# Another order of work in the first four units of a streaming encoder layer, and its input-embedding weights loaded as bf16 by GpSimd

## The diff under test

It alters the program order of units 0 to 3 on all engines, and the way of w_ple.
- SyncE loads tile 4 (sample rows) ahead of the pooling weights, the counts and the caches, and tile 8 ahead of the first gate weights.
- TensorE does the second B projection of unit 0 before the transposes of tile 4; transposes of tiles 5 and 6 move to later places in unit 2; in units 1 to 3 the first projection waits for its weights two row blocks at a time.
- ScalarE and VectorE interleave sample work, weight conversions and norms in another order.
- GpSimd issues w_out's transfers after the powers of tiles 7 to 9 and unit 2's products, where they stood ahead of them.
- w_ple no longer passes through staging and VectorE's product with 0.5: GpSimd's queue loads it as bf16, after the sample states, and the 0.5 goes into GpSimd's cast of p.

```diff
@@ first uses of the transpose bank, TensorE
-                    use_tr(("N", S0), (v_nT, S0 + 1))
                     use_bank(("B", n, 1), (a_zb, n + 1))
+                    use_tr(("N", S0), (v_nT, S0 + 1))
...
-            def proj(dst, wts, c, r, src, n, done):
+            def proj(dst, wts, c, r, src, n, done, landing=False):
                 for k in range(8):
+                    if landing and k % 2 == 0:
+                        wait_converted(e, ("in", c, k // 2))
...
             def ple(q):
                 if q == 0:
-                    wait_converted(e, ("ple", 0))
-                    wait_converted(e, ("ple", 1))
+                    e.wait_ge(d_wp, 16 * 2)
...
-                        if n < 4:
-                            for st in range(4):
-                                wait_converted(e, ("in", c, st))
-                        proj(take("A", n, 0), winA, c, 0, src, 512, pe_a)
+                        proj(take("A", n, 0), winA, c, 0, src, 512, pe_a, n < 4)
                         proj(take("A", n, 1), winA, c, 1, src, 512, pe_a)
-                    if n in (2, 3):
-                        n_transposes(2 * n + 1)
+                    if n == 3:
+                        n_transposes(7)
...
+                if n == 2:
+                    n_transposes(5)
                 if n == 0:
                     proj(take("B", n, 0), winB, c, 0, src, 512, pe_b)
+                    proj(take("B", n, 1), winB, c, 1, src, 512, pe_b)
                     n_transposes(S0)
-                    proj(take("B", n, 1), winB, c, 1, src, 512, pe_b)
...
-                if n in (2, 3):
-                    n_transposes(2 * n + 2)
+                if n == 3:
+                    n_transposes(8)
...
                     proj(take("B", n, 1), winB, c, 1, src, 512, pe_b)
+                    if n == 2:
+                        n_transposes(6)
@@ ScalarE, units 0 and 1 (units 2 and 3 likewise)
             square1(S0)
             u_copy(0)
             silu_a(0)
             scale1(S0)
-            convert_in(("in", 1, 2))
             v_copy(0)
             silu_b(0)
+            convert_in(("in", 1, 2))
+            u_copy_s(0)
             convert_in(("in", 1, 3))
-            halo_and_sample(0)
+            conv_and_silu_s(0)
+            u_copy(1)
             convert_in(("in", 1, 5))
-            u_copy(1)
+            silu_a(1)
             convert_in(("in", 2, 2))
+            u_copy_s(1)
             convert_in(("in", 2, 3))
-            silu_a(1)
-            halo_and_sample(1)
+            conv_and_silu_s(1)
@@ VectorE, units 2 and 3
-            window_sum(2)
-            pooled_s(2)
             u_mul(3)
             copy_hnT(7)
+            window_sum(2)
+            stat1(8)
+            pooled_s(2)
             pooled(2)
-            stat1(8)
             convert_gate(0)
             convert_gate(1)
             stat1(9)
             halo_u(3)
             u_mul_s(3)
             taps(3)
+            copy_hnT(8)
             b_mul(3)
             mix_b(2)
-            copy_hnT(8)
...
+            convert_gate(2)
+            convert_gate(3)
             for n in range(4, NU):
-                if n == 5:
-                    e.wait_ge(g_st, 2)
-                    e.wait_ge(v_spl, 4)
-                    for k in (0, 1):
-                        convert(("ple", k), wpb[:, k, :], 0.5)
...
                 if n == 4:
-                    for k in (2, 3, 4, 5):
+                    mix_b_s()
+                    for k in (4, 6):
                         convert_gate(k)
                 add_out(w_at[n])
                 if n == 4:
-                    for k in (6, 7):
+                    for k in (7, 5):
                         convert_gate(k)
-                    mix_b_s()
@@ GpSimd
-                e.tensor_copy(out=pT[m % 2][:, :, 0:T], in_=pin[:, :, 0:T]).then_inc(g_pT, 1)
+                e.tensor_scalar(out=pT[m % 2][:, :, 0:T], in0=pin[:, :, 0:T], scalar1=0.5, scalar2=None,
+                                op0=ALU.mult).then_inc(g_pT, 1)
...
             v_hist(1)
+            mix_a(2)
+            pow1(7)
+            mix_a_s(2)
+            pow1(8)
+            v_hist(2)
+            pow1(9)
 
             e.wait_ge(a_sq1, 4)
             e.wait_ge(a_hsq, 1)
             for k in range(8):
                 e.dma_start(out=woutb[:, k, :], in_=w_out[k * 128:(k + 1) * 128, :]).then_inc(d_wo, 16)
-            pow1(7)
-            mix_a(2)
-            mix_a_s(2)
-            pow1(8)
-            v_hist(2)
-            pow1(9)
             mix_a(3)
             mix_a_s(3)
             v_hist(3)
             states_of_sample()
+
+            e.wait_ge(v_spl, 4)
+            e.wait_ge(g_st, 2)
+            for k in range(2):
+                e.dma_start(out=wpb[:, k, :], in_=w_ple[k * 128:(k + 1) * 128, :]).then_inc(d_wp, 16)
@@ SyncE
             load_in(0, 1, 6)
+            load_xn(4)
             load_stage(("pool", 0))
...
-            load_xn(4)
             load_in(1, 0, 6)
...
             load_xn(7)
+            load_xn(8)
             load_stage(("gate", 0))
-            load_xn(8)
...
-            load_stage(("ple", 0))
-            load_stage(("ple", 1))
```

More of the change, by code:

```diff
@@ L131, in build @@
         d_p, d_prm, d_idb, d_halo, d_cch, d_wo = sem("d_p"), sem("d_prm"), sem("d_idb"), sem("d_halo"), sem("d_caches"), sem("d_wout")
+        d_wp = sem("d_wple")
         d_gfin, d_icnt = sem("d_gfin"), sem("d_icnt")
@@ L238, in build @@
         first += [("in", c, s) for c in range(1, 4) for s in range(6)]
-        rest = [("gate", k) for k in range(8)] + [("ple", k) for k in range(2)]
-        rest_views = [V_XO + 2, V_XO + 3, V_YT[0], V_YT[1], V_GFIN, V_TH, V_XO + 1, V_XO + 2, V_XO + 3, V_GFIN]
+        rest = [("gate", k) for k in range(8)]
+        rest_views = [V_XO + 2, V_XO + 3, V_YT[0], V_YT[1], V_GFIN, V_TH, V_XO + 1, V_XO + 2]
         stages = first + rest
@@ L254, in stage_src @@
                 return w_gate[w[1] * 128:(w[1] + 1) * 128, :]
-            if w[0] == "ple":
-                return w_ple[w[1] * 128:(w[1] + 1) * 128, :]
             return pool_w.rearrange("g c d -> c g d")
@@ L337, in build @@
                     use_bank(("B", n, 0), (a_v, n + 1))
+                    use_bank(("B", n, 1), (a_zb, n + 1))
                     use_tr(("N", S0), (v_nT, S0 + 1))
-                    use_bank(("B", n, 1), (a_zb, n + 1))
                 if n in tr_at and not n_by_dma(tr_at[n]):
                     use_tr(("N", tr_at[n]), (v_nT, tr_at[n] + 1))
-                if n in (2, 3):
-                    use_tr(("N", 2 * n + 1), (v_nT, 2 * n + 2))
+                if n == 3:
+                    use_tr(("N", 7), (v_nT, 8))
             elif n in w_at:
@@ L365, in build @@
                 use_bank(("A", n, 3), (v_y, n + 1))
+            if n == 2:
+                use_tr(("N", 5), (v_nT, 6))
             if n < 4:
@@ L370, in build @@
                 use_bank(("M", n - 1), (v_m, n))
-            if n in (2, 3):
-                use_tr(("N", 2 * n + 2), (v_nT, 2 * n + 3))
+            if n == 3:
+                use_tr(("N", 8), (v_nT, 9))
             if 0 < n < NU:
@@ L378, in build @@
                 use_bank(("B", n, 1), (a_zb, n + 1))
+                if n == 2:
+                    use_tr(("N", 6), (v_nT, 7))
             if n <= NU and n in w_at and not o_by_dma(w_at[n]):
@@ L787, in scalar_program, with conv_and_silu_s @@
             convert_in(("in", 0, 5))
[L788 to L791, removed]
-            convert_in(("in", 1, 2))
[L793 to L797, removed]
+            def conv_and_silu_s(n):
                 conv0(n)
@@ L802, in halo_and_sample @@
                 silu_b_s(n)
-            halo_and_sample(0)
+            square1(S0)
+            u_copy(0)
+            silu_a(0)
+            scale1(S0)
+            v_copy(0)
+            silu_b(0)
+            convert_in(("in", 1, 2))
+            u_copy_s(0)
+            convert_in(("in", 1, 3))
+            conv_and_silu_s(0)
+            u_copy(1)
             convert_in(("in", 1, 5))
-            u_copy(1)
+            silu_a(1)
             convert_in(("in", 2, 2))
+            u_copy_s(1)
             convert_in(("in", 2, 3))
-            silu_a(1)
-            halo_and_sample(1)
-            square1(5)
+            conv_and_silu_s(1)
             v_copy(1)
             silu_b(1)
-            scale1(5)
+            square1(5)
             u_copy(2)
             convert_in(("in", 2, 5))
-            square1(6)
+            scale1(5)
             silu_a(2)
             convert_in(("in", 3, 2))
+            convert_in(("in", 3, 3))
+            square1(6)
+            u_copy_s(2)
+            conv_and_silu_s(2)
             scale1(6)
-            convert_in(("in", 3, 3))
-            halo_and_sample(2)
+            v_copy(2)
             square1(7)
-            v_copy(2)
             silu_b(2)
@@ L832, in scalar_program @@
             square1(9)
-            halo_and_sample(3)
+            u_copy_s(3)
```

(29 more changed lines are left out.)

## The program it belongs to

```python
def layer(h, p, conv_hist, pool_hist, pos, ...):          # D_MODEL 1024, W_A = W_B = 512
    hn = rmsnorm(h, g_mix)
    proj = hn @ w_in                                      # 1024 x 3072
    hA, bA, cA, zA, vB, zB = jnp.split(proj, [...], axis=-1)
    yA, new_conv = short_conv_mixer(hA, bA, cA, zA, ...)  # b * conv3(c * h) * silu(z)
    yB, new_pool = pooling_mixer(vB, zB, ...)             # windows 2/4/8/16, 128x128 map per group
    h = h + jnp.concatenate([yA, yB], axis=-1) @ w_out    # 1024 x 1024
    gate = jax.nn.sigmoid(rmsnorm(h, g_ple) @ w_ple_gate) # 1024 x 1024
    h = h + (p @ w_ple) * gate                            # p: 256 columns
    return h, new_conv, new_pool
# then a last rmsnorm with g_final; the same layer for 2 x 16384 prompt and 32 x 32 sample rows
```

## Baseline

| | before |
|---|---|
| median of 3 runs | 662.46 us (661.89 to 771.13) |
| profiled execution, its own time | 660.08 us |
| its span, slowest core | 658.5 us (cores 655.1 to 658.5) |
| TensorE matmuls busy | 629.5 us, 96% of the span |
| VectorE / ScalarE / GpSimd busy | 344.6 / 345.8 / 269.5 us |
| TensorE busy from 140 to 640 us | 498.2 of 500 us |
| chain that ended last | PE 86%, DVE 4%, DMA 4%, issue 2%, ACT 2% |

### One profiled run, no edit

The page is one execution under the profiler, slowest core; times in us unless marked ns, Lnnn a source line. Parts: engine busy times, 40 slices in busy tenths (PEclk is TensorE's granted clock), DMA queues, the critical chain, the costliest instruction groups (busy, mean ns, idle before and its releaser), DMA issues.

```text
span 658.5 us, 10999 instructions; the slowest of 8 cores (655.1 to 658.5 us)
## 1 busy us (share of the span) xinstructions
PE 629.5 (96%) x3180; PEld 297.5 (45%) x3180; DVE 344.6 (52%) x590; ACT 345.8 (53%) x582; POOL 269.5 (41%) x322
## 2 busy tenths in 40 slices
PE   5899889999999999999999999999999999999993
PEld 4365434444444444444444444444444444444441
DVE  3477787544444555454445544454445444454554
ACT  4678634655554555555554555555555344444452
POOL 2157234533554336423653336323653236422443
PEclk8999989999999999999999999999999999999998
DMA  8999975743353455543354345554233222242122
GB/s 243 325 322 316 243 202 155 236 116 92 97 161 88 120 129 160 128 129 104 75 159 105 104 128 160 129 128 128 80 103 91 60 70 88 81 112 67 64 97 96
DMA packets 73129, 90.43 MB, mean 137 GB/s; under 512 B 52704, under 2 KB 53728, under 8 KB 73072
## 3 DMA queue, kind: packets, MB, share of 16 engines
q1 hardware_dynamic: 22288, 75.31, 34.3%
q10 hardware_dynamic: 49632, 12.33, 11.7%
q0 software_dynamic: 1152, 2.10, 1.9%
HBM read 62.02 MB, written 17.48 MB: 121 GB/s over the span
## 4 chain that ended last, share of the span: by engine, by line
PE 86%; DVE 4%; DMA 4%; issue 2%; ACT 2%; DVEq 0%; POOLq 0%; POOL 0%; SPq 0%; ACTq 0%
PE PB L426 45%; PE PB L520 17%; PE PB L513 17%; PE PB L528 4%; DMA xn<-xs 2%; DMA xn<-xp 1%; PE PB L478 1%; DMA hbT<-hb 1%; PE TR L454 1%; PE PB L488 1%; DVE wgb L1072 1%; DVE tA L961 0%; DVE tA L958 0%; ACT winA L768 0%; DVE yT L1006 0%
## 5 line engine op out<-in xcount | busy, mean ns | idle before, releaser
L426 PE MATMUL PB<-hnT,winA 128*128 128x512 bf16 x992 | 225.9, 381 | 3.2 <-DVE hnT L893 2.3
L1242 POOL TENSOR_TENSOR st<-st,nh 128x1 f32<-128x1 f32 x99 | 58.0, 585 | 258.6 <-DVE st L876 126.2
L426 PEld LDWEIGHTS PB<-hnT,winA 128*128 128x128 bf16 x992 | 97.1, 98 | 120.7 <-issue 6.6
L520 PE MATMUL PB<-wgb,hbT 128*128 128x512 bf16 x528 | 119.5, 379 | 2.4 <-DVE hbT L902 1.8
L426 PE MATMUL PB<-hnT,winB 128*128 128x512 bf16 x512 | 117.3, 382 | 0.0
L513 PE MATMUL PB<-woutb,yT 128*128 128x512 bf16 x512 | 115.7, 379 | 1.3 <-DVE yT L1006 1.2
L1326 POOL TENSOR_TENSOR xo<-xo,th 128x1024 f32<-128x1024 f32 x32 | 75.3, 2353 | 26.7 <-DVE th L916 26.7
L520 PEld LDWEIGHTS PB<-wgb,hbT 128*128 128x128 bf16 x528 | 51.3, 98 | 65.5 <-issue 4.7
L909 DVE TENSOR_TENSOR xo<-PB,xo 128x512 f32<-128x512 f32 x66 | 45.5, 691 | 62.0 <-PE PB L513 62.0
L513 PEld LDWEIGHTS PB<-woutb,yT 128*128 128x128 bf16 x512 | 49.9, 98 | 62.0 <-issue 1.9
L426 PEld LDWEIGHTS PB<-hnT,winB 128*128 128x128 bf16 x512 | 50.4, 99 | 60.6 <-issue 1.6
(11 more groups left out here) (125 smaller groups left out, 601.3 us busy)
## 6 DMA issues: line engine op xcount, KB each, us to landing
xn<-xp SPq DMA_DIRECT2D x32, 512.0 KB, 6.1
xo<-xp SPq DMA_DIRECT2D x32, 512.0 KB, 3.7
yp<-xo SPq DMA_DIRECT2D x31, 512.0 KB, 3.1
xo<-w_in SPq DMA_DIRECT2D x9, 512.0 KB, 12.8
pin<-ppT SPq DMA_DIRECT2D x8, 512.0 KB, 5.4
yT<-w_in SPq DMA_DIRECT2D x6, 512.0 KB, 10.8
xo<-w_gate SPq DMA_DIRECT2D x4, 512.0 KB, 15.2
woutb<-w_out POOLq DMA_DIRECT2D x8, 256.0 KB, 18.7
```

The lines of the kernel that those rows point to most:

```text
L426: mm = e.matmul(dst[:, 0:n], lhsT=wts[:, c, k, r * 128:(r + 1) * 128], rhs=src[:, k, 0:n], start=(k == 0), stop=(k == 7))
L520: mm = e.matmul(b[:, :], lhsT=hbT[:, k, :], rhs=wgb[:, k, hf * 512:(hf + 1) * 512], start=(k == 0), stop=(k == 7))
L1242: e.tensor_tensor(out=col, in0=col, in1=nh[:, :], op=ALU.pow).then_inc(done, 1)
```

## Expected

TensorE was taken as the bound from about 140 us, so only prologue losses could move the time: some 9 us, taken as 7, of which about 3.5 remain after waiting for w_out; 662.5 minus 3.5 is 659.0 us, range 654.0 to 665.5.

## On the chip

Run time went up by 0.94%.

| | before | after |
|---|---|---|
| median of the timed runs | 662.37 us | 668.31 us (667.25 to 669.75) |
| profiled execution, its own time | 660.08 us | 669.75 us |
| its span, slowest core (mean of the eight) | 658.5 us (657.3) | 668.2 us (663.9) |
| TensorE matmuls busy | 629.5 us | 631.9 us |

The ratio after to before is 1.0094, with a 95% interval from 1.0069 to 1.0118: the change makes the kernel slower by about 6 us. The ratio leaves out the one run of the kernel before that took 771.13 us, in a slower state of the chip.

What follows compares the result with a forecast made beforehand.

Steps and rivals of the forecast that it cites:

- w_out becomes the last of the same bytes and lands at about 90 us: Before unit 4's first output product: w_out, issued later, still lands at about 90 us, near the 91 us of before.
- an issue at 73 to 76 us: GpSimd's queue: w_out's transfers are issued only behind the power of tile 9, put at 73 to 76 us.
- DMA engines that stay full until 90 us in any order: Prologue loads: the DMA engines are full until 90 us anyway, so w_out is only the last of the same bytes.
- a lead of 7 us of the other work at that point: Unit 4's first output product, at 93.95 us before: compute side ahead by 7 us, from some 9 us of losses.
- The two losses named: TensorE: unit 0, 2.35 us idle plus about 1.5 slow; turn to unit 4, 1.16 and 2.30 idle plus slow matmuls.
- the strongest way to the slow side: w_out takes 27.5 us from issue near 77; first output product at 104, kernel about 672 us; over 2% slower: 0.03.

## Looking back

### Why the prediction of a faster kernel was wrong

The forecast was 659.0 us, 3.5 us faster, with a range of 654.0 to 665.5 us; measured were 668.31 us, a ratio of 1.0094.

**The main cause is the later issue of w_out's transfers.** On the eight cores GpSimd began to issue them at 58.0 to 61.5 us before and at 80.3 to 81.5 us after, so that TensorE waited 2.4 to 7.5 us for them at the first output product, and ran that product in 5.2 to 6.2 us instead of 3.6 on seven of eight cores. Two runs show it from both sides. With the transfers alone put back in the changed kernel, the ratio to the kernel before was 1.0005 (0.9994 to 1.0016). With them alone moved late in the kernel before, it was 1.0083 (1.0068 to 1.0098). The rest of the change is worth nothing that was measured.

**The step that failed: "w_out becomes the last of the same bytes and lands at about 90 us".** It counted on an issue at 73 to 76 us and on DMA engines that stay full until 90 us in any order. Both were wrong. The issue stood behind the power of tile 9, and that behind VectorE's statistics, which came only at 80 us, after unit 2's pooling and two gate conversions in VectorE's program. And on the slowest core the busy share of the DMA engines from 70 to 90 us fell from 1.02 and 1.04 (kernel before, two windows of 10 us) to 0.78 and 0.75. Against a share of 1.00 that is 10 us times 0.22 plus 10 us times 0.25, so an estimated 4.7 us of supply that was missing later; SyncE could not fill it, as it waited for a staging buffer. The cores agree with this: the four whose share from 80 to 90 us was 0.71 to 0.75 waited 4.3 to 7.5 us for w_out, the four with 0.93 to 1.02 waited 2.4 to 3.8 us. w_out landed at 97 to 104 us.

The emptier engines are only a part of it. With w_out's transfers alone moved late in the kernel before, the share was 0.93 and 0.98 in the mean of the cores, and TensorE still waited 2.1 to 4.9 us; the three cores with 1.04 to 1.06 from 80 to 90 us waited 2.1 to 2.5 us. So a late issue costs time on full engines too. Why the last of the same bytes does not land at 90 us even there, no run shows.

**The second step that failed: a lead of 7 us of the other work at that point.** The two losses named were indeed removed: the 2.35 us gap in unit 0 shrank to 0.95, with no slow projection behind it, and the 2.30 us at the turn to unit 4 and the slow sixteen matmuls there went. But the sum added up losses as if nothing would replace them. The next product of unit 1 waited for the convolution that frees its bank, so that it began only 1.4 us sooner (39.22 beside 40.61 us). Then the new order made waits of its own: 1.70 us because VectorE converted weights ahead of the first pooling, 2.23 us because the mean and the power of tile 5 stood behind a weight conversion and behind GpSimd's window sums, 2.15 us for unit 3's pooling (0.9 to 1.0 with w_out put back, so in part an effect of its late issue). Behind the second and the third TensorE ran for some time, on four of the eight cores each, at the lower of its two clock levels, 1.2 instead of 2.4 GHz (on the slowest core the granted clock was 0.63 in the mean from 61 to 65 us and 0.66 from 91 to 96): the work there took 3.41 us where it takes 2.16 at full rate, and 5.30 where it takes 3.62, so 1.25 and 1.68 us more. TensorE was free for the output product at 95.4 us in the mean, and VectorE's last operand for it was there at 95.5 us: 1.6 us or more behind the 93.85 us at which the product began before, not 7 us ahead.

**Would the lead have paid off? No run shows that it does.** With w_out put back and the first two of these waits mended, TensorE was free at 90.7 us, but VectorE's operand came at 91.6 us, so the product could have begun near 92.0 us, 1.9 us ahead of before (an estimate: 0.36 us behind the operand, as measured where nothing else held the product). It began at 93.6 us, as w_out landed last, and the ratio was 1.0012 (0.9999 to 1.0025). GpSimd issued w_out 2.9 us later in that order than in the kernel before (62.6 beside 59.7 us in the mean). Counted from its last issue and its longest landing, an estimate, w_out was there at 93.3 us, and at 91.8 us in the kernel before. So even there a lead of more than 2 us would have met w_out, and whether an issue at 59.7 us keeps the 1.9 us was not run.

When in addition SyncE's later loads were held back until w_out had landed, w_out took at most 16.7 to 19.7 us, beside 26.3 to 27.7 us, and nobody waited for it, but on the slowest core a gate weight came at 104 us, and the kernel was slower, 1.0046 (1.0031 to 1.0062). So w_out is slow in part because it shares full DMA engines with loads that are needed soon after. The Trainium skill, page "DMA: Bandwidth & Descriptors", section "Queues, rings and completion order", says that each DMA engine takes turns between the queues that have work for it; that drop agrees with it. In both orders tried with w_out issued near 63 us the supply gave back what the compute side had gained. Whether a third order of loads would keep it is open.

**What was right.** The prediction saw the late issue, the wait on all of w_out and the place where it would be paid, and named as the strongest way to the slow side just what happened, with 672 us. That size came from the kernel before, where w_out took up to 27.5 us to land; issued late, it took at most 12.8 to 18.5 us on the eight cores, so the loss was 6 us, not 10. It lay outside the range, because the sum let w_out land at about 90 us whatever the time of its issue.

A residue stays unexplained: with w_out put back the first output product still began 1.2 us later than before (95.05 beside 93.85 us), while the time was the same within 0.1%. About half a microsecond of it is the sample mix, now ahead of the gate weights, which removed a wait of 0.37 to 0.59 us in unit 5.

### What to carry to other kernels

When the DMA engines are full in a prologue, the issue time of each load counts, above all on a queue whose engine also computes: behind other work it starts late, as here by 21 us, and the engines can run emptier meanwhile (0.75 instead of 1.04). Before summing waits of the compute side, look whether the supply at the first common point leaves room for the lead; and look in each in-order engine for what a moved instruction now stands behind. A load held back for another only moves the wait if the next consumer comes as soon.

### What the hardware showed that was not expected

The cast of p on GpSimd became nearly three times as long by taking in the factor 0.5. Tile pT, before and after (min/median/max in ns):

```profile
L1261 POOL CAST pT<-pin x9: 396/1036/1037, 106.3 to 615.3; 128x1024 bf16<-128x1024 f32 x8, 128x256 bf16<-128x256 f32 x1
```

```profile
L1267 POOL TENSOR_SCALAR pT<-pin x9: 855/2776/2779, 117.1 to 625.0; 128x1024 bf16<-128x1024 f32 x8, 128x256 bf16<-128x256 f32 x1
```

It adds 1.7 us in each of eight blocks, and no loss from it showed: with w_out put back the kernel took as long as before. No run changed the cast alone.

Small operations of VectorE took longer while GpSimd worked. Timeline of VectorE after:

```profile
38.99 3.02 DVE L1074 TENSOR_SCALAR winB<-th,prm_sb 128x256 bf16<-128x256 f32 x4
41.93 1.35 DVE L1029 SCALAR_TENSOR_TENSOR wgb<-pT,prm_sb,wgb 128x128 f32<-128x128 f32 x1
...
71.59 1.33 DVE L1074 TENSOR_SCALAR winB<-xo,prm_sb 128x256 bf16<-128x256 f32 x4
```

A conversion of four pieces took 3.02 us while GpSimd ran window sums (36.6 to 41.9 us) and 1.33 us while GpSimd had little more than a 0.51 us product; the longer one stands ahead of the late pooling of unit 1 in VectorE's program. The Trainium skill, page "SBUF — State Buffer", section "SBUF: two separate sides", says that the two engines share one pair of ports as an exclusive lock, held for a whole instruction, for some of VectorE's operations; the traces agree in direction, but no run here took GpSimd's work away to show it alone.
